# Output projection and router as a pipeline over single tiles, with w_out loaded in the place of the keys

### What is the reference?

```python
mixed = jnp.concatenate([gla_out, att_out], axis=-1)
h = h + mixed @ w_out[l]
u = _rmsnorm(h, norm2_w[l])
# in _hier_moe(u, ...):
g_logits = hf @ wg.astype(f32) + bg.astype(f32)                     # 4 groups
e_logits = jnp.einsum('td,gde->tge', hf, we.astype(f32)) + be       # 32 experts
# top group, top-2 experts in it, SwiGLU experts, weighted sum back to the token
```

### Which lines change?

`w_out` gets a place in the arena from column M0 + 16384 on, which in stage B belongs to the keys. Its DMA moves from the start of POOL's stage C to the end of POOL's stage B, behind a wait for the last scores (`p_S`).

Stage C becomes a loop over single tiles. In step n PE projects tile n, runs the router of tile n-2 and transposes tile n-1. ACT takes the norm of tile n, then copies the transposes of n-1. DVE adds the residual of tile n, the router's bias of tile n-3, and scales tile n. The banks are dealt out anew: projections in pf0 to pf3, transposes in pf4 and pf5, router in the two banks that stage B used for its sums (`plg`). SP's and POOL's loops are as before. Since the router's scratch now lies on `xo` and `h2t`, DVE waits for the last stores before `route`.

```diff
@@ arena @@
-        wout = sb("wout", [128, 8, D], BF16)
         xo = [sb("xo%d" % i, [128, D]) for i in range(2)]
...
+        AR.off = max(AR.off, M0 + 16384)
+        wout = sb("wout", [128, 8, D], BF16)
@@ pool_B, at its end @@
+            e.wait_ge(p_S, NIT)
+            e.dma_start(out=wout, in_=w_out.rearrange("(c p) n -> p c n", p=128)).then_inc(c_wo, 16)
@@ pool_C, at its start @@
-            e.dma_start(out=wout, in_=w_out.rearrange("(c p) n -> p c n", p=128)).then_inc(c_wo, 16)
@@ pe_C @@
-            for m in range(0, NTO, 2):
-                for s_ in range(2):
...
+            for n in range(NTO + 2):
+                if n < NTO:
+                    if n > 1:
+                        e.wait_ge(d_h2, 2 * (n - 1))
                     for cg in range(2):
-                        pt = pf[3 * s_ + cg]
+                        pt = pf[2 * (n % 2) + cg]
...
+                if n > 1:
+                    j = n - 2
+                    e.wait_ge(a_u2T, 2 * (j + 1))
+                    if j > 1:
+                        e.wait_ge(d_lg, j - 1)
...
+                if 0 < n <= NTO:
+                    j = n - 1
+                    e.wait_ge(d_u2, j + 1)
+                    if j > 0:
+                        e.wait_ge(a_u2T, 2 * j)
...
@@ dve_C @@
+            for n in range(NTO + 3):
...
+                if n > 2:
+                    j = n - 3
+                    e.wait_ge(p_rt, j + 1)
+                    e.tensor_tensor(out=LG[:, j, :], in0=plg[j % 2][:, 0:36], in1=rbbc, op=ALU.add).then_inc(d_lg, 1)
...
+            e.wait_ge(st_h2[0], 16 * (NTO // 2))
+            e.wait_ge(st_h2[1], 16 * (NTO // 2))
+            e.wait_ge(pl_u2, NTO)
+            e.wait_ge(p_tu, 2 * NTO)
             route()
```

More of the change, by code:

```diff
@@ L1244, in build_program @@
         p_rk, d_idx, d_wrow, st_xb = sem("p_rk"), sem("d_idx"), sem("d_wrow"), sem("st_xb")
+        plg = puz
         def sp_C(e):
@@ L1274, in pe_C @@
                                            start=False, stop=(c == 3))
                         ins.then_inc(p_cg, 1)
-                for s_ in range(2):
-                    io = m + s_
-                    e.wait_ge(d_u2, io + 1)
+                if n > 1:
[3 more added lines that the diff above has]
+                        e.wait_ge(d_lg, j - 1)
+                    for c in range(8):
+                        ins = e.matmul(plg[j % 2][:, 0:36], lhsT=u2Tf[j % 2][:, c, :], rhs=wr[:, c, :], start=(c == 0), stop=(c == 7))
+                    ins.then_inc(p_rt, 1)
@@ L1279, in pe_C @@
+                if 0 < n <= NTO:
[3 more added lines that the diff above has]
+                        e.wait_ge(a_u2T, 2 * j)
                     for half in range(2):
-                        pt = pf[3 * s_ + (2 if half == 0 else 0)]
+                        pt = pf[4 + half]
                         for c in range(4):
                             cc = half * 4 + c
-                            ins = e.transpose(out=pt[:, c * 128:(c + 1) * 128], in_=u2[s_][:, cc * 128:(cc + 1) * 128], identity=cm[:, 0, :])
+                            ins = e.transpose(out=pt[:, c * 128:(c + 1) * 128], in_=u2[j % 2][:, cc * 128:(cc + 1) * 128], identity=cm[:, 0, :])
@@ L1284, in pe_C @@
                         ins.then_inc(p_tu, 1)
[L1285 to L1290, removed]
             e.wait_ge(d_lg, NTO)
@@ L1304, in act_C @@
         def act_C(e):
[L1305 to L1319, removed]
+            for n in range(NTO + 1):
+                if n < NTO:
+                    b = n % 2
+                    e.wait_ge(d_h2, 2 * (n + 1))
+                    if n > 0:
+                        e.wait_ge(a_rs, 3 * n)
+                    e.activation(out=junk2, in_=h2t[b], func=AF.Square, accum_out=ss2[:, b:b + 1]).then_inc(a_rs, 1)
+                    e.wait_ge(a_rs, 3 * n + 1)
+                    if n > 1:
+                        e.wait_ge(d_u2, n - 1)
+                    e.activation(out=rs2[:, b:b + 1], in_=ss2[:, b:b + 1], func=AF.Ln, scale=1.0 / D, bias=epsc).then_inc(a_rs, 1)
+                    e.wait_ge(a_rs, 3 * n + 2)
+                    e.activation(out=rs2[:, b:b + 1], in_=rs2[:, b:b + 1], func=AF.Exp, scale=-0.5).then_inc(a_rs, 1)
+                if n > 0:
+                    j = n - 1
+                    if j > 1:
+                        e.wait_ge(p_rt, j - 1)
@@ L1320, in act_C @@
                     for half in range(2):
-                        e.wait_ge(p_tu, 2 * io + half + 1)
-                        e.activation(out=u2Tf[s_][:, half * 4:half * 4 + 4, :].rearrange("p c t -> p (c t)"),
-                                     in_=pf[3 * s_ + (2 if half == 0 else 0)][:, :], func=AF.Copy).then_inc(a_u2T, 1)
+                        e.wait_ge(p_tu, 2 * j + half + 1)
+                        e.activation(out=u2Tf[j % 2][:, half * 4:half * 4 + 4, :].rearrange("p c t -> p (c t)"), in_=pf[4 + half][:, :], func=AF.Copy).then_inc(a_u2T, 1)
@@ L1454, in place @@
                 e.tensor_scalar(out=wrow, in0=eidv, scalar1=128.0, scalar2=rvec[:, 90:91], op0=ALU.mult, op1=ALU.add).then_inc(d_wrow, 1)
[L1456 to L1462, removed]
+            for n in range(NTO + 3):
+                if n < NTO:
+                    b = n % 2
+                    e.wait_ge(ld_xo[b], 16 * (n // 2 + 1))
+                    if n > 1:
+                        e.wait_ge(st_h2[b], 16 * (n // 2))
+                        e.wait_ge(a_rs, 3 * (n - 2) + 1)
@@ L1463, in dve_C @@
                     for cg in range(2):
-                        e.wait_ge(p_cg, 2 * io + cg + 1)
-                        e.tensor_tensor(out=h2t[s_][:, cg * 512:(cg + 1) * 512], in0=pf[3 * s_ + cg][:, :], in1=xo[s_][:, cg * 512:(cg + 1) * 512],
+                        e.wait_ge(p_cg, 2 * n + cg + 1)
+                        e.tensor_tensor(out=h2t[b][:, cg * 512:(cg + 1) * 512], in0=pf[2 * b + cg][:, :], in1=xo[b][:, cg * 512:(cg + 1) * 512],
                                         op=ALU.add).then_inc(d_h2, 1)
[L1467 to L1478, removed]
+                if n > 2:
+                    j = n - 3
+                    e.wait_ge(p_rt, j + 1)
+                    e.tensor_tensor(out=LG[:, j, :], in0=plg[j % 2][:, 0:36], in1=rbbc, op=ALU.add).then_inc(d_lg, 1)
+                if n < NTO:
+                    e.wait_ge(a_rs, 3 * n + 3)
+                    e.wait_ge(d_h2, 2 * (n + 1))
+                    if n > 1:
+                        e.wait_ge(p_tu, 2 * (n - 1))
+                        e.wait_ge(pl_u2, n - 1)
+                    e.scalar_tensor_tensor(out=u2[b], in0=h2t[b], scalar=rs2[:, b:b + 1], in1=n2bc, op0=ALU.mult, op1=ALU.mult).then_inc(d_u2, 1)
```

10 lines of the change are left out of this document (3 added, 7 removed).

### Where does the old version spend its time?

The page is one execution under the profiler, slowest core; times in us unless marked ns, Lnnn a source line. Parts: engine busy times, 40 slices in busy tenths (PEclk is TensorE's granted clock), DMA queues, the critical chain, the costliest instruction groups (busy, mean ns, idle before and its releaser), DMA issues.

```text
span 1932.0 us, 32085 instructions; the slowest of 8 cores (1905.3 to 1932.0 us)
## 1 busy us (share of the span) xinstructions
PE 1226.1 (63%) x9989; PEld 790.4 (41%) x10108; DVE 875.5 (45%) x1740; ACT 651.2 (34%) x1539; POOL 588.1 (30%) x650
## 2 busy tenths in 40 slices
PE   1679888887677575388840496666667776666300
PEld 1345444444344453155530364444444454444200
DVE  1344555564455599322250653333334333333255
ACT  1455556655488987222210111111111111111032
POOL 2123444442253342112106143333333333332000
PEclk9898999998856998576765698888888888888755
DMA  9643334333263120874504199999999999999498
GB/s 189 124 137 107 113 119 125 122 120 122 72 185 100 51 51 2 151 176 108 132 22 181 44 178 195 194 192 191 190 189 192 190 190 189 190 190 185 120 321 317
DMA packets 143425, 288.25 MB, mean 149 GB/s; under 512 B 33269, under 2 KB 74357, under 8 KB 133020
## 3 DMA queue, kind: packets, MB, share of 16 engines
q0 software_dynamic: 63040, 134.81, 39.9%
q1 hardware_dynamic: 80220, 151.39, 25.9%
HBM read 506.47 MB, written 101.94 MB: 315 GB/s over the span
## 4 chain that ended last, share of the span: by engine, by line
DMA 32%; PE 31%; ACT 12%; issue 11%; DVE 6%; POOL 5%; ACTq 1%; POOLq 1%; SPq 0%; DVEq 0%; another core or an unknown queue 0%
DMA YT<-arena 21%; PE p_pf L439 7%; DMA arena<-YT 4%; PE p_pf L1289 3%; DMA arena<-w_in 2%; PE p_pf L459 2%; PE p_pf L1655 2%; DMA arena<-ewu 2%; ACT arena L1167 2%; PE p_pf L1271 2%; PE p_pf L1273 2%; PE p_pf L1643 2%; ACT arena L520 2%; PE p_pf L477 1%; PE p_pb L1143 1%
## 5 line engine op out<-in xcount | busy, mean ns | idle before, releaser
L1643 PE MATMUL p_pf<-arena 128*128 128x192 bf16 x2048 | 214.3, 272 | 179.4 <-DVE arena L1810 163.8
L1643 PEld LDWEIGHTS p_pf<-arena 128*128 128x128 bf16 x2048 | 195.3, 108 | 197.8 <-issue 186.4
L439 PE MATMUL p_pf<-arena 128*128 128x512 bf16 x976 | 258.6, 412 | 14.0 <-DMA arena<-w_in 9.8
L1731 ACT ACTIVATE arena<-p_pf 128x192 f32<-128x192 f32 x128 | 42.1, 331 | 425.7 <-PE p_pf L1643 230.9
L1558 POOL DMA_INDIRECT arena<-ewg,arena x30 | 31.2, 1040 | 412.7 <-PE p_pf L1694 380.3
L439 PEld LDWEIGHTS p_pf<-arena 128*128 128x128 bf16 x1024 | 99.1, 103 | 123.9 <-issue 36.7
L1167 ACT ACTIVATE arena<-p_pf,arena 128x512 bf16<-128x512 f32 x192 | 128.8, 832 | 14.7 <-PE p_pf L1116 14.3
L1655 PE MATMUL p_pf<-arena 128*128 128x512 bf16 x450 | 115.0, 412 | 7.0 <-issue 4.9
L1817 DVE TENSOR_TENSOR arena<-arena,p_pf 128x512 bf16<-128x512 f32 x30 | 73.0, 2432 | 99.9 <-PE p_pf L1655 99.9
L1776 DVE SCALAR_TENSOR_TENSOR arena<-arena 128x2 f32<-128x2 f32 x32 | 5.3, 165 | 214.4 <-DMA YT<-arena 214.4
L1143 PE MATMUL p_pb<-arena 128*64 128x128 bf16 (+1 forms) x1280 | 62.3, 235 | 44.5 <-POOL arena L1187 22.8
(11 more groups left out here) (250 smaller groups left out, 2707.1 us busy)
## 6 DMA issues: line engine op xcount, KB each, us to landing
arena<-ewg POOLq DMA_DIRECT2D x32, 1024.0 KB
arena<-ewu POOLq DMA_DIRECT2D x32, 1024.0 KB
arena<-ewd POOLq DMA_DIRECT2D x32, 1024.0 KB
arena<-xw SPq DMA_DIRECT2D x48, 512.0 KB, 4.8
XB<-arena SPq DMA_DIRECT2D x78, 258.0 KB, 5.4
arena<-YT SPq DMA_DIRECT2D x16, 1024.0 KB, 14.9
arena<-XB SPq DMA_DIRECT2D x62, 258.0 KB
arena<-XB SPq DMA_DIRECT2D x64, 129.0 KB
```

What stands on the lines that cost most here:

```text
L439: ins = e.matmul(t[:, 0:c1 - c0], lhsT=xnT[i % 2][:, c, :], rhs=win[:, c, c0:c1], start=(c == 0), stop=(c == 7))
L1643: ins = e.matmul(pf[u % 3][:, t * 256:t * 256 + CAP], lhsT=w[:, c, fc * 128:(fc + 1) * 128], rhs=xT[ex % 2][:, c, :], start=(c == 0), stop ...
L1731: e.activation(out=sgb[q % 2][:, 0:CAP], in_=pf[u % 3][:, 0:CAP], func=AF.Silu).then_inc(a_sl, 1)
```

### What were the times without the change?

| | |
|---|---|
| median of 3 runs | 1933.71 us (1930.98 to 1940.17) |
| profiled execution | 1933.84 us; its span on the slowest core 1932.0 us |
| spans of the 8 cores | 1905.3 to 1932.0 us |
| busy PE / DVE / ACT / POOL | 63% / 45% / 34% / 30% of the span |
| chain that ended last | DMA 32%, PE 31%, ACT 12%, issue 11% |

### What was predicted before the run?

It took stage C's pairs to be bound by PE's chain back to itself and, more, PE's lower clock, besides w_out's wait. 836 + 25.5 + 41.7 + 3.4 + 13.3 = 919.9 instead of 986.95 gave 1867 us, range 1841 to 1900.

### What happened to the run time?

Change in run time: -3.7%.

The changed kernel takes 1860.94 us (median; 1856.06 to 1884.47 in 4 runs), the kernel before 1936.94 beside it (1930.98 to 1951.65). The ratio is 0.963 (95% interval 0.960 to 0.966). The profiled execution took 1856.06 us; its slowest core, 6, spans 1854.3. A second measurement of the same kernel, beside e5 to e7 and on their chip, gave 1866.84 beside 1935.12, ratio 0.966 (0.962 to 0.971).

A forecast was written before the change was run, and what follows sets the result against it.

The forecast's parts named there:

- w_out: Start of stage C: w_out's DMA, issued after the last mask, lands before the gate opens; gain 20.0 us.
- The tile on PE: Stage C's loop: projection 3.45, transposes 1.07 and router 1.90 us make a warm tile of 6.42 us, 12.14 cold.
- The chain is covered: Between a tile's projection and its transposes: 5.38 us of chain lie under 8.3 us of other PE work, 2.9 to spare.
- rival 3: Stage C's loop falls into series: 18.4 us a tile, 2024 us in all; chance 0.04.
- The clock: PE in stage C's loop: tiles run warm at 2.4 GHz, with 3.4 us once for starts after DMA waits.
- Rival 2: PE's clock falls in every tile: 11.03 us a tile, 1907 us; never warm 1923 us; chance 0.13.
- The DMAs: Stage C's xo loads and stores beside expert loads: 9.15 us a tile until 836, and for 2.8 tiles beside expert 2.
- a buffer's turn: Stage C's adds: issue 0.4, store landing 16.5 and adds 1.4 make 18.3 us for two tiles; 8 us without loads.
- Sum: Stage C's last bias comes at 919.9 instead of 986.95, which gives 1867 us for the kernel.
- Stage M gives nothing back: Stage M, behind stage C, moves a fixed amount of data, so stage C's gain arrives at the end in full.
- Rival 1: w_out's load isn't hidden: its transfer starts only when DVE stops at 781.9, PE waits 19 us, 1886 us; chance 0.07.
- the old price: Start of stage C: without the 26 us of normalization as cover, w_out's load costs what it did before.

The follow-up runs named there:

- e5: e3 with each router's matmuls issued twice: 1883.52 us for the one profiled execution, no ratio.
- e7: The changed kernel with expert 0's up and down loads early and seven expert loads behind the last tile copy: 1838.97 us, ratio 0.950.
- e1: The kernel before with only w_out's load moved, the loop over pairs kept: 1913.63 us, ratio 0.989.
- e2: The changed kernel with w_out's load put back to the start of POOL's stage C, so the pipeline alone: 1875.01 us, ratio 0.969.
- e4: The changed kernel with the xo and h2t buffers made one ring of four, xo loaded two tiles ahead: 1867.46 us, ratio 0.964.
- e3: The changed kernel with all nine loads of experts 0 to 2 behind the last tile's copy: 1855.92 us, ratio 0.957.
- e6: The changed kernel with five expert loads in stage B behind w_out, and expert 2's behind the last copy: 1855.27 us, ratio 0.959.
- e8: e6 with POOL's drain moved ahead of w_out and the five early loads: 1852.03 us, ratio 0.956.
- e9: The changed kernel with POOL's drain ahead, three expert loads early and six behind the last tile's copy: 1844.27 us, ratio 0.952.

### Why the prediction came out as it did

Predicted 1867 us, measured 1860.94 and 1866.84. By its steps:

- **w_out, 20.0 us.** Right in kind: issued at 751.7 (predicted 755.5), landed at 767 (774.7), no wait left (this is core 6, whose attention ends 3 us earlier than that of core 0 in the rows). e1 prices it at 18.6 alone, e2 against the change at 13.7. The step missed that the two parts share time: while PE waits for w_out, the experts' loads move on.
- **The tile on PE, 6.42 us.** 6.1. The router, for which no row stood, takes 1.71 at 2.4 GHz (taken: 1.90), the transposes 0.90 (1.07), the projection 3.46 (3.45). The lower end of the bound was the right one to take.
- **The chain is covered.** Right: DVE's adds waited 5.6 us for PE in all, and PE ran 6.05 of 6.10 us in a free tile; so rival 3 (series) is out. The new waits ahead of the routing cost nothing: routing and scatter take 73.9 us before and 74.0 after.
- **The clock, 3.4 us once.** Free tiles stand at 1.00. It fell around the DMA waits, where the DMA sets the time anyway, and behind expert 2's wait. There router and transposes took 3.60 and 1.75 instead of 1.71 and 0.90, and the projections some 0.3 more: 3.1 us. Rival 2 (it falls in every tile) is out, but not by far: e5 shows it half fulfilled with 1.8 us more between projections. The rule weighed there, of the Trainium skill's page "TensorE: Matmul & The Clock Gate" (Part 1: The HAM clock gate), that the gate follows how busy PE has been, gives the right clock for this loop; e5's 0.87 with PE busy for 80.00 of 80 us disagrees with it read so plainly, as the routers in the earlier trace rows did.
- **The DMAs: 9.15 us a tile until 836, then 2.8 tiles beside expert 2.** The size was right, the cause wrong. On core 6 the seventh tile's add ended at 840.7, after 19.0, 19.1 and 16.7 us for two tiles each (predicted 18.3), and expert 2 cost one step of 15.7 instead of 6.1, 9.6 us (predicted 2.8 x 2.7 = 7.6). The step that failed is "a buffer's turn": a turn made of latencies gets shorter with more buffers, and e4's didn't. The 16.5 us in the earlier trace rows were themselves made by the share of the rings that SP's queue got (without loads a store takes 5.0 us in e3), so the same number came out by either road: that the size fitted is in part luck, and for four buffers the same step missed (e4).
- **Sum.** From the attention's last operation (779.1) to the last bias (916.9) 137.8 us on core 6; predicted 781.9 to 919.9, 138.0. Some errors cancel: w_out landing earlier changed nothing behind the gate, tiles 0.3 us cheaper, expert 2's wait 2 us dearer, the end 12.4 us instead of 13.3. That the two sums differ by 0.2 us is therefore no measure of how well the steps were known.
- **Stage M gives nothing back.** Right: 744.2 us before and 738.9 to 746.6 in the versions since. Its DMA share is 1.03 from 1040 to 1720 (1.01 in the earlier trace rows).
- **Rival 1 (w_out not hidden)** is out: it landed at 767, while DVE was busy (19.80 of the 22 us from 757 to 779). The Trainium skill's page "SBUF — State Buffer" (Who interferes with whom), cited there, has VectorE holding up descriptors that GpSimd writes in its two-port modes, and counts operations on two tensors, as DVE's are here, among those that didn't stall a DMA. That agrees: the 15.3 us show no hold-up.

One claim stood unpriced: that w_out's cover, once lost, would bring back "the old price", PE's wait alone. e6 to e8 show a dearer edge: POOL's drain waits for POOL's transfers, so a w_out that lands behind the attention's end should hold the gate and with it all five engines, SP's first xo too. The changed kernel's own trace has this wait: on core 6 POOL's drain lasts 15.98 us, to 767.10, and w_out landed at 767.01. That is 12 us ahead of the attention's end, so it costs nothing here; a run with w_out itself that late wasn't made.

### What carries over to other kernels?

A wait for a DMA whose landing time grows when another queue is busy was a share of the rings here, not a latency: before adding a buffer, see whether the DMA share is at 1.0, and move the other queue's transfers into a stage where the rings are idle. The changed kernel's experts' loads cost its tiles 30 us (e3), and moving two of the nine ahead of the stage and seven behind the tiles, where routing leaves room, made it another 28 us faster (e7). If DMAs are issued ahead of a gate, see whether the drain in it waits for them: in e6 that held all engines for 20 us, and with the drain ahead (e8) the wait was gone, though the loads then met the tiles and only 3.5 us were left. For the clock, look at what stands between two groups of projections: here 2.6 us of router and transposes kept it at 2.4 GHz, with 4.4 us it fell in more than half of the tiles.

### What did the runs show of the hardware that was not expected?

- POOL's drain passes only when the DMAs that POOL itself issued have landed: in the changed kernel it ends 0.08 to 0.09 us behind w_out's landing on all eight cores, after 14 to 18 us, and in e7 0.17 us behind the second load's (cores 0 to 2); in e6 it took 43.10 us. With the drain ahead of the DMAs it takes 1.25 us (e8), and the wait is gone on every core (e8, e9). The Trainium skill's page "Perfetto Trace Analysis" (DMA Instruction — SWDGE (GPSIMD)) has GpSimd's processors still writing descriptors while the DMA engines already work on the first ones, as the descriptor buffer fills. A drain that waited for the descriptors alone could thus wait until nearly the end, but it should pass ahead of the landing. No drain here does, so the runs speak for a wait for the landing itself; what in GpSimd holds it stays open.
- PE works without a gap in e3 and in e5, and is granted 1.00 in the one and 0.87 in the other, where the routers run twice. In e5 the clock falls and is back within the same tile, and falls again one or two tiles later (steps of 7.9 and 9.5 us).
